# A hybrid decoder layer on eight cores: attention in 192-key tiles and pairs, spread over a longer stretch, with the softmax scaling on GpSimd

### Which function is being tuned?

```python
h = _rmsnorm(x, norm1_g) * (1.0 + sc1) + sh1              # sh, sc, g from silu(c) @ w_ada + b_ada
b_gate, c_gate, xa, q, k, v, ga, gb = jnp.split(h @ w_in, cuts, axis=-1)
u = c_gate * xa
uc, new_conv = _causal_conv(u, conv_buf, conv_w)           # width 3
ya = (b_gate * uc) @ w_conv_out
o, k_state, v_state = attend(q, k, v, attn_sinks)
yb = o @ w_attn_out
x = x + g1 * ((jax.nn.sigmoid(ga) * ya + jax.nn.sigmoid(gb) * yb) @ w_mix_out)
h2 = _rmsnorm(x, norm2_g) * (1.0 + sc2) + sh2
a, val = jnp.split(h2 @ w_up, 2, axis=-1)
ac, new_ffn = _causal_conv(a, ffn_buf, ffn_conv_w)
x = x + g2 * ((jax.nn.gelu(ac, approximate=False) * val) @ w_down)
# outputs: _rmsnorm(x, final_g), and the states of the convs and of the window

def _sink_attend(q, k, v, dist, valid, sinks):             # window 128, 16 heads of 64, 4 KV heads
    s = jnp.einsum('...qhgd,...khd->...hgqk', q, k) * (HEAD_DIM ** -0.5)
    s = s - _alibi_slopes()[:, :, None, None] * dist[..., None, None, :, :]
    s = jnp.where(valid[..., None, None, :, :], s, NEG_INF)
    m = jnp.maximum(jnp.max(s, axis=-1, keepdims=True), sink)
    p = jnp.exp(s - m)
    p = p / (jnp.sum(p, axis=-1, keepdims=True) + jnp.exp(sink - m))
    return jnp.einsum('...hgqk,...khd->...qhgd', p, v)
```

### What was edited?

1. **Smaller tiles.** Each prompt unit computes scores per 64 queries against the 192 keys that can lie in their window, with two heads in the two halves of the partitions: 8 score matmuls of 192 columns instead of 4 of 256. The bias is added in one instruction, and the maximum follows at once. The slope of the exp comes from a column, and the first block of a prompt is masked instead of skipped.
2. **Pairs.** The weighted sum is done once for two units (8 matmuls), four slots after the second one's scores.
3. **Longer stretch.** Half of the q projection (j 4 to 7) and the second gate's projection (`gb`) move into the middle stage; units are spread over all of it. The gate stage keeps the product with `w_attn_out` alone.
4. **Orders.** k, q and v go group by group; four first-group units of the FFN come before the second group's; FFN buffers alternate by unit; stores of y, the next chunk's input loads and the cache copies move from the SP queue to ScalarE's queue.
5. **GpSimd.** The scaling by 1/sum and the copy of the sinks' column (from a stage's third unit on) are issued by GpSimd between its weight loads; VectorE keeps the reciprocal. P has three buffers instead of two.

```diff
-    for block in ([("q", j) for j in range(4)], [("q", j) for j in range(4, 8)], [("k", c) for c in range(2)]):
-        for gi in range(2):
-            units += [b + (gi,) for b in block]
+    for gi in range(2):
+        units += [("k", c, gi) for c in range(2)] + [("q", j, gi) for j in range(4)]
+        units += [("v", tt, gi) for tt in group_tiles(ci, gi)]
     out = []
     fins = [("fin", tt, 0) for tt in range(ntiles(ci - 1))] if ci > 0 else []
     for i, u in enumerate(units):
         out.append(u)
-        if ci > 0 and i % 2 == 1 and fins:
+        if ci > 0 and i % 3 == 1 and fins:
...
+    prompt = [("p", qb, c, u) for c in range(2) for qb in range(nqb) for u in range(2)]
...
+    base = [(("q", j, gi), 8 * sizes[gi]) for gi in range(2) for j in range(4, 8)]
...
+    for j, gi in steps:
+        base.append((("gb", j, gi), 8 * sizes[gi]))
...
-    span = MID_SHARE * total / (len(units) + 3)
-    out, pend, done, nxt = [], [], 0.0, 0
-    extras = []
-    slot = 0
+    span = total / (len(units) + LAG)
+    out, pend, done, slot = [], [], 0.0, 0
     for b, w in base:
-        while slot < len(units) + 3 and done >= slot * span:
-            out += [p[1] for p in pend]
+        while slot < len(units) + LAG and done >= slot * span:
+            out += pend
             pend = []
-            if slot >= 3 and UNITS[units[slot - 3]][0] == "p":
-                out.append(("PV", units[slot - 3]))
+            if slot >= LAG and UNITS[units[slot - LAG]][0] == "p" and UNITS[units[slot - LAG]][3] == 1:
+                out.append(("PV", units[slot - LAG]))
             if 1 <= slot <= len(units):
-                g = units[slot - 1]
-                out.append(("N", g))
-            if slot >= 2 and slot - 2 < len(units) and UNITS[units[slot - 2]] == ("s", 3):
+                out.append(("N", units[slot - 1]))
+            if 2 <= slot < len(units) + 2 and UNITS[units[slot - 2]] == ("s", 3):
                 out.append(("BD", 0))
-            if slot >= 3 and UNITS[units[slot - 3]] == ("s", 3):
+            if 3 <= slot < len(units) + 3 and UNITS[units[slot - 3]] == ("s", 3):
                 out.append(("sPV", 0))
-                pend.append([2, ("sPV", 1)])
+                pend.append(("sPV", 1))
             if slot < len(units):
-                g = units[slot]
-                out.append(("S", g))
-                pend += [[1, ("R", g)], [2, ("E", g)], [3, ("F", g)]]
...
+                pend.append(("E", units[slot]))
...
+    return [(jf, 0) for jf in range(NUE)] + [(jf, 1) for jf in range(NUE)] + [(jf, gi) for jf in range(NUE, NJF) for gi in range(2)]
...
-                    for m2 in range(2):
-                        for half in range(2):
-                            ins = e.matmul(ps[:, half, m2 * 256 + lo:m2 * 256 + 256],
-                                           lhsT=AR[half * 64:(half + 1) * 64, 4 * c + 2 * u + m2, qs:qs + 128],
-                                           rhs=kT[half * 64:(half + 1) * 64, c, qs + lo:qs + 256], start=True, stop=True)
+                        if ci == 0 and qs == 0:
+                            e.wait_ge(S["dve_set"], at("dve_set", "k0"))
+                    for ab in range(2):
+                        for m2 in range(2):
+                            for half in range(2):
+                                ins = e.matmul(ps[m2 * 64:(m2 + 1) * 64, half, ab * 192:(ab + 1) * 192],
+                                               lhsT=AR[half * 64:(half + 1) * 64, 4 * c + 2 * u + m2, qs + ab * 64:qs + ab * 64 + 64],
+                                               rhs=kT[half * 64:(half + 1) * 64, c, qs + ab * 64:qs + ab * 64 + 192], start=True, stop=True)
...
+                low, high, full = slice(0, 64), slice(64, 128), slice(0, 128)
                 for half in range(2):
-                    hk = 2 * c + half
-                    for kb in ([1] if lone else [0, 1]):
-                        rhs = PT[PROMPT_NO[g] % 3][:, 2 * half:2 * half + 2, :] if lone else (
-                            PT[PROMPT_NO[g] % 3][:, :, :].rearrange("p (e b) q -> p e b q", b=2)[:, 2 * half:2 * half + 2, kb, :])
-                        ins = e.matmul(ps[half * 64:(half + 1) * 64, 4, u * 256:(u + 1) * 256].rearrange("p (m q) -> p m q", m=2),
-                                       lhsT=vsb[:, qb + kb, hk * 64:(hk + 1) * 64], rhs=rhs, start=(lone or kb == 0), stop=(kb == 1))
+                    ins = e.matmul(outs[half][:, 0], lhsT=vsb[low, qb + 1, cols[half]], rhs=weights_of(half, low, 1), start=True, stop=False)
+                ins.then_inc(S["pe_low"], tick("pe_low", g))
+                for half in range(2):
+                    e.matmul(outs[half][:, 0], lhsT=vsb[full, qb, cols[half]], rhs=weights_of(half, full, 0), start=False, stop=True)
+                    e.matmul(outs[half][:, 1], lhsT=vsb[full, qb + 1, cols[half]], rhs=weights_of(half, full, 2), start=True, stop=False)
+                e.wait_ge(S["pe_low"], at("pe_low", g))
+                for half in range(2):
+                    ins = e.matmul(outs[half][:, 1], lhsT=vsb[high, qb, cols[half]], rhs=weights_of(half, high, 1), start=False, stop=True)
...
+                    n, col = 192, 2 * (2 * unit[2] + unit[3])
+                    slope = slopes[:, col:col + 2].unsqueeze(2).to_broadcast([128, 2, 2])
+                    bias = Dk[:, 0:192].unsqueeze(1).unsqueeze(1).to_broadcast([128, 2, 2, 192])
+                    if ci == 0 and unit[1] == 0:
+                        bias = Dk[:, 192:576].rearrange("p (a k) -> p a k", a=2).unsqueeze(1).to_broadcast([128, 2, 2, 192])
...
+                if g - UNIT_BASE[ci] < 2:
+                    e.tensor_copy(out=sn[slot][:, :, n].rearrange("p (b m) -> p b m", b=2), in_=sink_of(g))
+                else:
+                    e.wait_ge(S["pool_sink"], at("pool_sink", g))
...
-                for part in range(2):
-                    in0 = ps[:, part, 0:2 * width].rearrange("p (m k) -> p m k", m=2)[:, :, lo:hi]
-                    ins = e.tensor_tensor(out=sn[slot][:, 2 * part:2 * part + 2, lo:hi], in0=in0,
-                                          in1=bias[:, lo:hi].unsqueeze(1).to_broadcast([128, 2, hi - lo]), op=ALU.add)
-                ins.then_inc(S["dve_M"], tick("dve_M", g))
-            def maxima(ci, g):
-                unit = UNITS[g]
-                slot = g % 2
+                e.tensor_tensor(out=sn[slot][:, :, 0:n].rearrange("p (b m) k -> p b m k", b=2),
+                                in0=ps[:, 0:2, 0:2 * n].rearrange("p b (m k) -> p b m k", m=2), in1=bias, op=ALU.add).then_inc(
+                    S["dve_M"], tick("dve_M", g))
...
+            def normalise(g):
+                unit = UNITS[g]
+                slot = g % 2
+                ci = max(i for i in range(NCH) if UNIT_BASE[i] <= g)
+                e.wait_ge(S["dve_rc"], at("dve_rc", g))
+                if g + 2 < UNIT_BASE[ci] + len(units_of(ci)):
+                    n = 192 if UNITS[g + 2][0] == "p" else 136
+                    e.tensor_copy(out=sn[slot][:, :, n].rearrange("p (b m) -> p b m", b=2), in_=sink_of(g + 2)).then_inc(
+                        S["pool_sink"], tick("pool_sink", g + 2))
+                if g >= 3:
+                    name, key = moved_sem(g - 3)
+                    e.wait_ge(S[name], at(name, *key))
+                if ci > 0 and g - UNIT_BASE[ci] < 2:
+                    e.wait_ge(S["dve_dn"], at("dve_dn", ci - 1, 1, ntiles(ci - 1) - 1))
+                n = 192 if unit[0] == "p" else 128
+                for i in range(4):
+                    ins = e.tensor_scalar(out=P[g % 3][:, i * n:(i + 1) * n], in0=ex[slot][:, i, 0:n], scalar1=smx[:, slot, 2, i:i + 1],
+                                          scalar2=None, op0=ALU.mult)
+                if unit[0] == "s":
+                    r = unit[1]
+                    ins = e.tensor_tensor(out=Pn[:, r * 32:(r + 1) * 32].rearrange("p (s t) -> p s t", t=8), in0=ex[slot][:, :, 128:136],
+                                          in1=smx[:, slot, 2, :].unsqueeze(2).to_broadcast([128, 4, 8]), op=ALU.mult)
+                ins.then_inc(S["pool_ps"], tick("pool_ps", g))
+            todo = list(range(len(UNITS)))
             for k, key in enumerate(LOADS):
+                while todo and RING_OVER[k] and at("place", "N", todo[0]) <= max(at("place", i) for i in RING_OVER[k]):
+                    normalise(todo.pop(0))
...
+                        if tt + 2 < ntiles(ci + 1):
+                            row0 = row_of(ci + 1, tt + 2)
+                            e.wait_ge(S["act_xn"], at("act_xn", 1, ci + 1, tt))
+                            e.dma_start(out=xl[tt % 2][:], in_=xin[row0:row0 + 128, :]).then_inc(S["d_xl%d" % (tt % 2)], 16)
```

More of the change, by code:

```diff
@@ L41, with head_of @@
 MASKED = -1e30
[L44 to L45 removed]
+LAG = 4
+def head_of(c, u, half, m2):
+    return 4 * (2 * c + half) + 2 * u + m2
 def slope_of(h):
@@ L90, in order_qk @@
             out.append(("mod", 2, 0))
+    assert not fins
     return out
@@ L156, in order_mid @@
```

(83 more changed lines are left out.)

525 lines of the change are left out of this document (250 added, 275 removed).

### Where does the old version spend its time?

How to read it: one execution, slowest core, us unless ns; L and a number is a source line. 1 busy time by engine, 2 the same in 40 slices (tenths; PEclk the granted TensorE clock), 3 DMA queues, 4 the chain that set the end, 5 groups by cost and what they waited for, 6 DMA issues and landing times.

```text
span 1578.5 us, 25146 instructions; the slowest of 8 cores (1525.2 to 1578.5 us)
## 1 busy us (share of the span) xinstructions
PE 1224.8 (78%) x7632; PEld 653.5 (41%) x7632; DVE 768.5 (49%) x1775; ACT 591.0 (37%) x1573; POOL 102.8 (7%) x196
## 2 busy tenths in 40 slices
PE   0096477699799949948779969995976668959997
PEld 0063233255356514524335526652443334525553
DVE  0035465433566414556653356651435566346645
ACT  2323234321655531324442164562033344245632
POOL 0000000000010000000000001000000000000100
PEclk9998789799899979979889989997988799989999
DMA  9857978757599474986466567649299347675754
GB/s 171 144 103 127 95 117 112 93 102 134 94 154 160 87 154 60 217 135 117 75 89 101 91 107 121 105 90 147 41 208 157 71 74 131 122 133 86 127 113 113
DMA packets 142305, 184.71 MB, mean 117 GB/s; under 512 B 108704, under 2 KB 111776, under 8 KB 138144
## 3 DMA queue, kind: packets, MB, share of 16 engines
q0 software_dynamic: 29440, 126.50, 49.2%
q1 hardware_dynamic: 110576, 48.74, 17.2%
q10 hardware_dynamic: 2160, 7.87, 1.8%
HBM read 273.89 MB, written 13.89 MB: 182 GB/s over the span
## 4 chain that ended last, share of the span: by engine, by line
PE 55%; DMA 21%; DVE 11%; ACT 7%; issue 5%; SPq 1%; DVEq 0%; ACTq 0%; POOLq 0%
PE ps L452 45%; DMA PT<-P 8%; PE ps L777 6%; DMA hT<-xn 5%; ACT xn L895 3%; DVE sn L1202 3%; DMA xl<-xin 3%; DVE smx L1216 2%; DMA ring<-wcv_t 2%; DVE P L1235 2%; DMA x<-xin 1%; ACT junk L813 1%; SPq L1521 1%; PE ps L675 1%; ACT xn L825 1%
## 5 line engine op out<-in xcount | busy, mean ns | idle before, releaser
L452 PE MATMUL ps<-hT,ring 128*128 128x512 bf16 (+2 forms) x4512 | 777.2, 332 | 110.5 <-ACT hT L839 53.1
L452 PEld LDWEIGHTS ps<-hT,ring 128*128 128x128 bf16 x4512 | 421.7, 101 | 439.1 <-issue 188.2
L777 PE MATMUL ps<-ring,arena 128*128 128x512 bf16 x748 | 166.6, 385 | 45.0 <-DVE tmp L1133 41.8
L895 ACT ACTIVATE xn<-sn,smx 128x257 bf16<-128x257 f32 (+1 forms) x256 | 125.6, 494 | 170.4 <-DVE smx L1219 170.4
L452 PE MATMUL ps<-arena,ring 128*128 128x512 bf16 (+2 forms) x768 | 134.9, 319 | 0.7 <-DVE M L1313 0.7
L777 PEld LDWEIGHTS ps<-ring,arena 128*128 128x128 bf16 x748 | 73.8, 99 | 136.7 <-issue 52.4
L1379 DVE SCALAR_TENSOR_TENSOR C_sb<-uext,vecB_sb,C_sb 128x512 f32<-128x512 bf16 (+1 forms) x110 | 70.9, 645 | 101.1 <-ACT C_sb L994 100.7
L985 ACT ACTIVATE uext<-ps 128x512 bf16<-128x512 f32 (+1 forms) x110 | 56.4, 513 | 134.2 <-PE ps L452 134.2
L919 ACT ACTIVATE ge<-ps 128x512 bf16<-128x512 f32 x96 | 44.8, 470 | 152.9 <-PE ps L452 127.0
L452 PEld LDWEIGHTS ps<-arena,ring 128*128 128x128 bf16 x768 | 71.0, 99 | 50.9 <-issue 4.1
L1092 DVE TENSOR_SCALAR hT<-hT,modT 128x256 bf16<-128x256 bf16 x96 | 26.0, 342 | 134.0 <-DMA hT<-xn 133.8
(11 more groups left out here) (116 smaller groups left out, 969.6 us busy)
## 6 DMA issues: line engine op xcount, KB each, us to landing
ring<-wup_t POOLq DMA_DIRECT2D x66, 512.0 KB, 7.2
ring<-wg_t POOLq DMA_DIRECT2D x48, 512.0 KB, 6.4
ring<-wcv_t POOLq DMA_DIRECT2D x24, 768.0 KB, 13.3
ring<-wdn_t POOLq DMA_DIRECT2D x12, 896.0 KB, 8.6
y<-x SPq DMA_DIRECT2D x17, 512.0 KB, 9.8
ring<-wadaT_t POOLq DMA_DIRECT2D x8, 1024.0 KB, 13.4
ring<-wq_t POOLq DMA_DIRECT2D x6, 1024.0 KB, 10.8
ring<-wmix_t POOLq DMA_DIRECT2D x6, 1024.0 KB, 9.7
```

The source lines that it names most:

```text
L452: ins = e.matmul(ps[:, b, 0:n], lhsT=lhs(kc), rhs=rhs(kc), start=(kc == 0), stop=(kc == 7))
L777: ins = e.matmul(ps[:, tt, 0:512], lhsT=AR[:, jf, tt * 128:(tt + 1) * 128], rhs=wv[:, jf - a, :], start=(jf == 0), stop=(jf == NJF - 1))
L895: ins = e.activation(out=ex[slot][:, i, lo:hi], in_=sn[slot][:, i, lo:hi], func=AF.Exp, scale=slope_of(head_of(unit[2], unit[3], i)) if un ...
```

### How fast was the old version?

| | |
|---|---|
| time, median of 3 | 1567.19 us (1564.34 to 1575.68) |
| profiled execution | 1580.09 us, span 1578.5 us on the slowest core, 1525.2 on the fastest |
| TensorE busy | 1224.8 us (78%), 7632 matmuls |
| VectorE / ScalarE busy | 768.5 us (49%) / 591.0 us (37%) |
| GpSimd busy | 102.8 us (7%) |
| mean granted TensorE clock, slowest core | 0.915 |
| chain that ended last | PE 55%, DMA 21%, DVE 11%, ACT 7%, issue 5% |

### Faster or slower?

Change in run time: -7.7%.

The changed kernel takes 1447.64 us (median of 4, 1444.15 to 1469.87) against 1568.06 us: a ratio of 0.9232, 95% interval 0.9191 to 0.9273, about 120 us less. The profiled execution took 1444.87 us.

What follows compares the result with a forecast made beforehand. TensorE was taken to be short of ready work, not speed, where softmax units are interleaved with projections. The sum was 1567 - 155 gained + 14 for score matmuls = 1426; predicted 1425 us, range 1370 to 1485.

Steps and rivals of the forecast that it cites:

- What bounded the kernel: In the three stages interleaving softmax units with projections, TensorE lacks ready work, not speed: busy 34.67 us of 50.
- Longer slots bring the transposed weights in time: Attention stages: slots 1.37 times as long and a lag of four take back 60 of 72 us waiting.
- Relief of VectorE: Attention units: VectorE drops four scalings and a quarter of bias and maximum work, giving back about 15 and 20 us.
- The way to slower: GpSimd's queue: scaling and weight loads wait for each other, 3 us in each of 68 units, 1630 us; slower 0.06.
- The residual between chunks: Between chunks: input loads taken off the SP queue give some 30 of 41.8 us waiting for a held-up residual.
- The score matmuls: Attention units: 8 matmuls of 192 columns instead of 4 of 256 cost about 14 us, lost first-block skip included.
- A fuller TensorE at a higher clock: On TensorE: being busier, at a higher granted clock, gives an estimated 20 us.
- the weights' term: Attention stages: 60 of the 72 us that TensorE waits for transposed weights come back.
- the 10 for the FFN's order: In the FFN: four first-group units placed before the second group's give an estimated 10 us.
- the scores', conv's and residual's terms: TensorE's waits: about 15 of 27 us for scores' eviction, 20 of 42 for conv's copy, 30 of 41.8 for the residual.
- the clock's 16: On TensorE: the gain from fuller work at a higher clock, put at 20 us.

### Why was the prediction right in its outcome, and where its steps missed?

I had forecast 1425 us with a range of 1370 to 1485 and a 91% chance of a gain; 1447.64 us lies in it, 22 us above the forecast.

**What bounded the kernel: right.** TensorE was short of ready work in the stretches with attention, not of speed. In the second of them it was busy 224.06 us of 280 at a granted clock of 0.90 (2.4 GHz is 1.00), and 211.91 of 240 at 0.96 after the change.

**The main cause: slack and relief in the attention stretches, which are worth most together, and a third thing in another place.** Of about 120 us gained, 86 lie in the three attention stretches (36, 39, 11 on the median core) and 34 between mix and next chunk. A kernel with neither the longer slots (units spread over the whole middle stage) nor GpSimd's scaling, but with the rest of the change, takes 1499.8 us; with GpSimd's scaling alone 1480.0; with the longer slots alone 1482.5 at best; with both 1444.9. So 55 us belong to the pair, 20 of them to GpSimd alone and at most 17 to the slots alone, and at least 18 exist only with both. The pair gives 30 us each in the first two attention stretches (295.5 to 265.5, 269.1 to 239.0) and nothing in the third. The other 29 of the 86 us come from the smaller tiles, the pairing, the lag of four, the third P buffer and the orders, which were not taken apart.

**Longer slots bring the transposed weights in time: over-sized, and mostly the wrong cause.** I had taken 60 of the 72.1 us of waiting back; 40.0 us stayed, so it was 32 on the slowest core (54.4 to 26.8 on the median core). But the kernel with neither longer slots nor GpSimd's scaling waits only 18.4: that fall came from the rest of the change. GpSimd's scaling alone brings the wait to 45.4 (its four scalings take 3 us a unit where VectorE's take 0.8, which probably is why), and the longer slots then take 19 us of it back. With the units paced over 73% of the stage, everything else as changed, the kernel took 1480.01 us, so the longer slots are worth 35 us beside GpSimd's scaling, and at most 17 without it. 23.3 us of the 40.0 are one stall in the chunk with the decode rows, where the shorter pace was in fact 12.7 us better, the first two attention stretches being 20.5 and 23.6 us worse with it.

**Relief of VectorE: the right term, under-sized.** I had counted 1.1 us of scaling per unit, worth 15 us of the scores' wait and 20 of the conv's; these waits fell by 26.3 (27.0 to 0.7) and 32.2 (42.1 to 9.9). The longer slots share in that: alone they bring the scores' wait from 21.6 to 0.0 on the median core, GpSimd alone to 3.9. With scaling and sinks back on VectorE the kernel took 1482.5 us at best, 37.6 more. With VectorE merely doing the scalings a second time, GpSimd's left in place, it took 1471.39 us (24.5 more than the changed kernel, its longest execution left out), and the conv's wait rose from 9.6 to 21.9. So VectorE's busy time is at most 24.5 of the 37.6 us and probably most of it. The wait for the P buffer in VectorE's queue may be part of the rest; that is not shown. Where it was long (39.6 us on two cores, 8.7 and 9.0 on two others) all transfers landed late, and TensorE waited for the weights themselves as well; with the wait on GpSimd such late transfers cost about as much (247.6 against 215.7 us on two cores in the last chunk). Why transfers are late on some cores stays open.

**The way to slower did not come.** I had feared that scaling and weight loads would block each other on GpSimd's queue, for 3 us a unit. GpSimd did wait 32.4 us for P buffers, and its scalings are slow, 757 ns against VectorE's 266 for the same 128x192, but four of them take 3 us in a slot of about 7. The Trainium skill, GPSIMD Engine Reference, section 4.1 Engine selection, calls a one-input operation on GpSimd "roughly line-rate"; these traces have it at 2.8 times VectorE's time, and the measurement decides.

**The residual between chunks: right size, wrong cause.** I had put 30 of the 41.8 us of waiting for VectorE's residual down to input loads leaving the SP queue, and 10 more us to the first four FFN units; between mix and next chunk 34 us were gained. With the four loads back on the SP queue those stretches took 206.0 and 201.4 us, no longer than after. With the modulation of the next chunk's hT put back ahead of VectorE's residuals they took 230.8 and 229.0, as before the change (228.7, 229.2), and TensorE waited 78.2 us for the residual on the slowest core; that order is the cause of the 34 us. The failed step is one of reading: the wait's name said that VectorE was late, its own wait ahead of it was for hT, and the change moved exactly that instruction behind the residuals. I had explained why hT was late instead of asking who need stand for it. That leaves nothing of the 34 that can be seen for the FFN's order, though no run put that back alone.

**The score matmuls: wrong sign.** I had charged 14 us for eight of 192 columns in place of four of 256, at 107 ns each. They take 0.38 us a unit against 0.43, and 0.36 against 0.39 where the clock is full. The step that failed is the 107 ns as a price per matmul: it is 10.3 us over 96 that already ran two at a time. Each of the new ones lasts 257 ns, yet 192 of them take 9.0 us, 47 ns each, as four at a time use the four quarters of the array. The Trainium skill, TensorEngine Tiling (Array Packing), section Tiling Modes, says that in 64x64 mode there are four tiles and "Tiles operate independently"; the trace agrees, with 192 of them in 9.0 us.

**A fuller TensorE at a higher clock: right in kind, under-sized.** I had 20 us for it; TensorE's busy time fell by 35.9 us with 264 more matmuls.

**Luck in the number.** The forecast is 22 us off, but its terms are further off and offset each other: against the profiles the weights' term was 28 us too large and the 10 for the FFN's order were not seen, the scores', conv's and residual's terms were 11, 12 and 12 too small, the clock's 16 and the score matmuls' 17, and 33 us of other waits that came in their place were not in the sum.

### What carries over to other kernels?

Work taken off the engine that feeds the critical one can pay even if an idle engine does it 2.8 times slower, but it lengthens the chain behind it, so it needs slack in the schedule to pay in full. Slack and relief were worth at most 17 and about 20 us singly and 55 together, so undo such things singly and jointly before crediting either. When a wait falls, look at whether it also falls without the thing that was meant to cure it. When one engine waits for another that itself waits, ask first whether the second wait can stand behind the work that is ready.

### What I had not expected of the hardware

- The same transposing DMAs land very unequally: in one stretch the longest took 27.6, 27.8, 45.0 and 51.6 us on the four cores of one die, weight loads were late on the same two cores (39.1 and 38.1 us at the longest against 19.7 and 19.9), and the stretch took 260.8, 261.8, 289.7 and 291.4 us. In the last chunk of the changed kernel one transposing DMA held TensorE for 23.3 us.
- VectorE's scaling of 128x192 takes 266 ns when GpSimd doesn't scale, and 279 and 370 ns (by destination) when GpSimd reads the same tile for its own scaling. Whether they share something or the destination matters was not taken apart.
- Eight matmuls of 64x64 by 192 columns cost TensorE less than four of 64x128 by 256: 0.36 against 0.39 us at full clock.
